# A decoder layer on one core: the expert choice of a head in three pieces, and merge gates by tanh

## The chip, the cores and the metric

The kernel runs on one core of one Trainium2 chip. The metric is the device time of one execution in microseconds (us): the median of repeated runs, and for one of them a hardware profile. Engines are named as in the profile: PE (TensorE; PEld its weight loads), DVE (VectorE), ACT (ScalarE), POOL (GpSimd), SP (SyncE, which here only issues DMAs). Lines (L1536) are lines of the kernel before.

## What is computed

One layer for 512 tokens of width 1024, all in float32. (1) RMSNorm, one input projection, three-branch sparse attention (8 heads) and a gMLP; the two branches are each projected to width 1024, multiplied by a sigmoid merge gate, summed, projected once more and added to the residual. (2) Cross-attention into 256 memory tokens. (3) PEER: 8 heads, each picks for every token 16 of 16384 single-neuron experts by product keys. (4) Final RMSNorm. The parts that the change touches:

```python
mg = jax.nn.sigmoid(merge_raw).reshape(B, S, N_BRANCHES, D)
y = mg[:, :, 0] * (o_nsa @ w_nsa_out) + mg[:, :, 1] * (o_gmlp @ w_gmlp_out)
h = h + y @ w_mix_out
...
half_s, half_i = lax.top_k(sc, PEER_TOPK)
cand_s = half_s[..., 0, :, None] + half_s[..., 1, None, :]
best_s, pos = lax.top_k(cand_s.reshape(...), PEER_TOPK)
gate = jax.nn.softmax(best_s, axis=-1)
a = gelu(jnp.einsum('btd,bted->bte', xc, peer_u[ec]))
out = jnp.einsum('bte,bted->btd', gc * a, peer_v[ec])
```

## The kernel before

Tokens go in four tiles of 128. **Stage 1** (`FIRST`, 0 to about 295 us) takes tile 0 through everything up to its PEER queries. **Stage 2** (about 295 to 985 us) runs two things side by side: the PEER part of tile 0, and for tiles 1 to 3 together (chunk 1) what stage 1 did for tile 0 (`SECOND`). **Stage 3** (985 us to the end) is the PEER part of tiles 1 to 3 and the final norms. Rows of the expert tables `peer_u` and `peer_v` are gathered from HBM by indirect DMAs that POOL issues (L720).

Stage 2 is 64 groups `G`, 8 heads `hd` times 8 groups `k`, each with two experts per token. In every group DVE makes two dots with gathered U rows (L1714) and, two groups later, adds two gathered V rows to `h` (L1734); ACT makes a gelu of the dots (L1374). The steps of `SECOND` are laid out ahead of time over the four quarters of each group by `interleaved()`; each engine's program runs its own share of a step there (`beside`), in this order on DVE: dot 0, quarter 0, add 0, quarter 1, dot 1, quarter 2, add 1, then the choice of experts if it is due, then quarter 3. A step is, for instance, one attention unit `att` (L951 scores on PE, L1536 mask and maximum on DVE, L1231 exponential on ACT, L969 transposes, L1239 copy, L961 product, L1551 sum on DVE), one merge-gate product `mg` (16 matmul records on L813, then L1292 on ACT), one block of the gated sum `y` (L1600 to L1605 on DVE), of the residual `mix` (L1615), of a norm (L1444 on DVE, L806 on PE) or of cross-attention `xa` (L1057, L1620, L1303, L1630, L1071). Engines run in order and are coupled by semaphores; the products of `SECOND` rotate through six PSUM banks, and PE takes a bank again when its reader has signalled (`free`).

For a head's choice, PE projects the queries (`project0`, L1089) at group `PROJECT_AT`, ACT copies them (L1326), PE makes the scores (`scores0`, L1097) at `SCORES_AT`, and ACT issues the DMA of the next head's weights (`next_head0`). At the end of group `TOPK_AT` DVE runs `topk`: the 16 best of each half (L1647 to L1659 on `sc_rest`), the 16 best of the 256 sums (L1670 to L1675), and the rows' numbers (L1677 to L1690). ACT's exponential `soft` (L1321) and DVE's `gate0` follow in the next group. In stage 3 the same function is called by `topk1`.

Of the kernel before, what the change touches and what calls it, by code (L numbers as in the profile page):

```python
# [10 lines left out]
ALU = mybir.AluOpType  # L11
# [27 lines left out]
N1 = NT - 1  # L39
# [17 lines left out]
HP_COPY_IN = {6: 1, 14: 2}  # L57
BESIDE_GROUPS = 62
EARLY_GATES = 6
PROJECT_AT, SCORES_AT, TOPK_AT = 1, 3, 4  # L60
LONG = ("kvc", "v", "vn", "vsw", "y", "mix", "xo", "t1")

UNITS = [(t, br, h) for t in range(NT) for br in (1, 2) for h in range(HEADS)]
# [289 lines left out]
def hybrid_block(nc, x, mem, gains, w_panels, w_gates, cmp_pe, cmp_b1, cmp_w2, ln_gb, ws_t, bs, peer_w,  # L353
                 peer_u, peer_v, out):
    ctx = ExitStack()
    with ctx:
# [224 lines left out]
        def free(ins, name):  # L581

            ins.then_inc(read_signal(name)[0], 1)
# [27 lines left out]
        def gate_of(ch, c, g):  # L611
            return sg1[c][:, g, :] if ch else sg0[:, c, g, :]
# [561 lines left out]
        def _(act):  # L1174
# [66 lines left out]
            def item(it):  # L1241
# [15 lines left out]
                elif key == "v":  # L1257
                    if ch and i == t0:

                        act.wait_ge(og_ready, t0)  # L1260
                    at_least(act, v_centred, i)
                    free(act.activation(gv[:], need(act, it), ACT.Gelu, accum_out=vsum[:, 0, i:i + 1]), it)
                elif key == "vn":
                    act.wait_ge(v_centred, t0 + n)
                    act.activation(vsum[:, 3, t0:t0 + n], vsum[:, 2, t0:t0 + n], ACT.Sqrt, bias=eps_col[:],
                                   scale=1.0 / GW).then_inc(v_std, 1)
                elif key == "hid":
                    lo, hi = CMP_COLS[ch]
                    act.wait_ge(small_loaded, 16 * 7)
                    src = need(act, it)  # L1270
                    for c in range(2):
                        dst = hidT[:, i, c, :].rearrange("p (g c) -> p g c", g=GROUPS)[:, :, lo:hi]
                        act.activation(dst, src[:, c * P:c * P + 2 * (hi - lo)].rearrange("p (g c) -> p g c", g=GROUPS),
                                       ACT.Gelu, bias=b1_sb[:, i, c:c + 1]).then_inc(hid_ready, 1)
                elif key == "u":
                    free(act.activation(uT[ch][:, i, :], need(act, it)[:, 0:w], ACT.Gelu), it)
                elif key == "c":
                    compressed(ch, i)
                elif key == "att":
                    attend(ch, i)  # L1280
                elif key == "ot":
                    src = need(act, it).rearrange("p (k n) -> p k n", k=4)
                    free(act.activation(oT[ch][:, :, own_cols(i)], src, ACT.Copy), it)
                elif key == "xk":
                    free(act.activation(xkT[:, i, :], need(act, it)[:, 0:MEM], ACT.Copy), it)
                elif key == "mg":
                    g = it[3]
                    src = need(act, (f"m{g}", ch, i))
                    if ch and i == EARLY_GATES and g == 0:

                        act.wait_ge(probs_ready, len(UNITS))
                    free(act.activation(gate_of(ch, i, g), src[:, 0:w], ACT.Sigmoid), (f"m{g}", ch, i))  # L1292
                elif key == "xq":
                    free(act.activation(xqT[ch][:, i, :], need(act, it)[:, 0:w], ACT.Copy), it)
                elif key == "xa":
                    if i < XH * n:
                        u = unit_no(ch, i)
                        src = need(act, ("xs", ch, i))
                        act.wait_ge(xnmax_ready, u)
                        if i >= 2:  # L1300

                            act.wait_ge(xp_ready, u - 2)
                        free(act.activation(xp[ch][:, i % 2, :], src[:, 0:MEM], ACT.Exp, bias=xst[:, 1, u - 1:u],  # L1303
                                            scale=XD_SCALE, accum_out=xst[:, 2, u - 1:u]), ("xs", ch, i))
                    if 2 <= i < XH * n + 2:
                        hd, t = divmod(i - 2, n)
                        src = need(act, ("xpt", ch, i - 2)).rearrange("p (m n) -> p m n", n=P)
                        if hd and t == 0:

                            need(act, ("xot", ch, hd - 1, 1))  # L1310
                        free(act.activation(xpT[ch][:, :, t * P:(t + 1) * P], src[:, 0:NM, :], ACT.Copy),
                             ("xpt", ch, i - 2))
# [53 lines left out]
            for G in range(ALL0):  # L1366
                hd, k = divmod(G, NG0)
                e = k * GE0
                if hd + 1 < PH and k == TOPK_AT + 1:
                    soft(hd + 1)  # L1370
                beside(BESIDE[G][0])
                beside(BESIDE[G][1])
# [65 lines left out]
        def _(dve):  # L1438
# [115 lines left out]
            def item(it):  # L1554
# [39 lines left out]
                elif key == "y":  # L1594
# [2 lines left out]
                    dve.wait_ge(mg_ready, 2 * (KD * ch + i) + 2)  # L1597
                    y = yT[ch][:, i, :]
                    src = need(dve, ("a", ch, i))
                    free(dve.tensor_tensor(y, src[:, 0:w], g0, ALU.mult), ("a", ch, i))  # L1600
                    src = need(dve, ("b", ch, i))
                    free(dve.tensor_tensor(g1, src[:, 0:w], g1, ALU.mult), ("b", ch, i))
                    was_read(dve, ("a", ch, i))
                    was_read(dve, ("b", ch, i))
                    dve.tensor_tensor(y, y, g1, ALU.add).then_inc(y_ready, 1)  # L1605
# [5 lines left out]
                elif key in ("mix", "xo"):  # L1611
                    part = h[:, t0 + it[3], i * 512:(i + 1) * 512]
                    if key == "mix":
                        dve.wait_ge(x_loaded[t0 + it[3]], 32 if ch else 16)
                    free(dve.tensor_tensor(part, need(dve, it), part, ALU.add), it)  # L1615
                elif key == "xa":
                    if i < XH * n:
                        u = unit_no(ch, i)
# [39 lines left out]
                    peer.join(n - 1)  # L1658
                    peer.step(dve.max_index(idx[:, 8:16], val[:, 8:16], rest))  # L1659

            def topk(q, slot, halves, ready, count, taken):


                at_least(dve, gate_ready, q)
                stand(dve, ready, count)
                top16([(halves(p), sc_rest[:, p, :], hv[:, p, :], hi[:, p, :]) for p in range(2)])
                peer.join()

                grid = [P, TOPK, TOPK]
                peer.link(dve.tensor_tensor(cand[:], hv[:, 0, :].unsqueeze(2).broadcast_to(grid),  # L1670
                                            hv[:, 1, :].unsqueeze(1).broadcast_to(grid), ALU.add))
# [1 line left out]
                top16([(cand[:].rearrange("p i j -> p (i j)"), cand_rest[:], best[:], pos[:])])  # L1673
                peer.join()
                dve.tensor_scalar(pst[:, 0:1], best[:, 0:1], -1.0, None, ALU.mult).then_inc(soft_bias, 1)  # L1675

                peer.step(dve.tensor_scalar(ij[:, 0, :], pos[:], 4, None, ALU.logical_shift_right))  # L1677
                peer.step(dve.tensor_scalar(ij[:, 1, :], pos[:], TOPK - 1, None, ALU.bitwise_and))
# [16 lines left out]
                peer.link(dve.reciprocal(pst[:, 2:3], pst[:, 1:2]))  # L1695
                dve.tensor_scalar(gate[:, slot, :], ex[:], pst[:, 2:3], None, ALU.mult).then_inc(gate_ready, 1)

            def topk0(hd):
                topk(hd, N1 + hd % 2, lambda p: bank[:, SCORES0, p * KEYS:(p + 1) * KEYS], scores0_done, hd + 1, hd - 1)

            def gate0(hd):
                topk_gate(hd, N1 + hd % 2)
# [3 lines left out]

            def topk1(b):
                i, hd = tile_head(b)
                topk(PICKS0 + b, b % N1, lambda p: scs[i][:, hd, p, :], sc_copied, 2 * hd + (1 if i < 2 else 2),
                     PICKS0 + b - N1 + 1)  # L1710

            def dots(u_rows, act_rows, e0, signal):
                for j in range(len(u_rows)):
# [28 lines left out]
                    elif it[0] not in ("q1", "s1"):  # L1742
                        item(it)

            topk0(0)
            for G in range(ALL0 + LAG0):
                hd, k = divmod(G, NG0)

# [3 lines left out]
                for j in range(GE0):  # L1752
# [7 lines left out]
                    if G < ALL0:  # L1760
                        if j == 0:
                            beside(BESIDE_DVE[G][1])
                if G >= ALL0:
                    continue
                if G == 0:
                    gate0(0)
                if hd + 1 < PH and k == TOPK_AT:
                    topk0(hd + 1)
                if hd + 1 < PH and k == TOPK_AT + 1:
                    gate0(hd + 1)  # L1770
                beside(BESIDE_DVE[G][3])

            def weigh1(g):
# [105 lines left out]
```

## Time and profile before

| | us |
|---|---|
| median of 3 runs (lowest, highest) | 1978.48 (1977.81, 1982.32) |
| the profiled execution | 1979.15 |
| span of its instructions | 1977.3 |
| PE busy | 1679.0 (85%) |
| DVE busy | 1227.0 (62%) |
| POOL busy | 1033.4 (52%) |
| ACT busy | 575.7 (29%) |
| DMA | 656.89 MB, mean 332 GB/s |

Busy times are sums over the span. The profiled execution took 1.85 us more than the span of its instructions. In a timeline row stand: start and length in us, engine, line, operation, output<-inputs, shape, how many instructions the row merges, and in brackets how long the engine was idle before it and who ended that. `<-issue` means that nothing that the profile shows ended the wait.

### The profile page before, as it was taken

What the parts mean: (1) busy time and instruction counts of PE and PEld (TensorE: products, weight loads), DVE (VectorE), ACT (ScalarE), POOL (GpSimd) and SP (SyncE); (2) the same over time, 40 slices, a digit from 0 to 9 for tenths busy, and PEclk for the clock granted to TensorE, in tenths of its full rate; (3) what the DMA queues carried; (4) which work ended last, traced back from release to release, by engine and by line L of the source; (5) the groups of instructions that cost most, each with busy time, mean ns of one, the idle gap of its engine ahead of it and who ended that gap; (6) DMA issues with size and microseconds to landing.
All of it is one profiled execution on the core that took longest, in us unless ns stands there. A gap on an engine that the chain in (4) does not pass through costs nothing.

```text
span 1977.3 us, 19098 instructions
## 1 busy us (share of the span) xinstructions
PE 1679.0 (85%) x6064; PEld 1020.3 (52%) x6064; DVE 1227.0 (62%) x3103; ACT 575.7 (29%) x1263; POOL 1033.4 (52%) x1072
## 2 busy tenths in 40 slices
PE   7999989899898997878689999778777687787776
PEld 7989867676565666657334444333333233333332
DVE  1123126777878677677676665776667666776664
ACT  2264211134576303422122222322222222212221
POOL 0000005535343444336577777577777777777773
PEclk9799999889798998988899999898889989989898
DMA  9435638878676788677799999999999999999995
GB/s 383 175 137 222 220 127 328 326 289 291 223 242 206 287 336 301 232 248 238 267 420 420 420 420 420 419 419 419 419 420 419 420 420 419 418 419 419 420 420 241
DMA packets 165843, 656.89 MB, mean 332 GB/s; under 512 B 18672, under 2 KB 18928, under 8 KB 152944
## 3 DMA queue, kind: packets, MB, share of 16 engines
q0 software_dynamic: 147456, 536.94, 69.6%
q1 hardware_dynamic: 17136, 109.31, 14.3%
q10 hardware_dynamic: 1152, 9.44, 1.2%
q8 instruction: 49, 0.80, 0.2%
q14 instruction: 50, 0.41, 0.1%
HBM read 653.51 MB, written 2.10 MB: 332 GB/s over the span
## 4 chain that ended last, share of the span: by engine, by line
DMA 18%; DVE 12%; PE 11%; POOL 7%; issue 3%; ACT 2%; DVEq 0%; POOLq 0%; SPq 0%; ACTq 0%
DMA V<-peer_v_dram,row_no 11%; PE bank L1157 8%; DMA U<-peer_u_dram,row_no 6%; DVE U L1714 6%; POOL U L720 4%; POOL V L720 3%; PE bank L1107 3%; ACT diag L1349 0%; DMA pw<-peer_w_dram 0%; DVE hot L1683 0%; DVE hot L1685 0%; DVE sel L1687 0%; DVE hi L1659 0%; ACT L1321 0%; DVE sc_rest L1652 0%
## 5 line engine op out<-in xcount | busy, mean ns | idle before, releaser
L1157 PE MATMUL bank<-V,diag 128*128 128x512 f32 x1520 | 734.7, 640 | 178.9 <-DMA V<-peer_v_dram,row_no 178.9
L720 POOL DMA_INDIRECT U<-peer_u_dram,row_no x512 | 513.9, 1004 | 341.0 <-DVE dot L1714 215.3
L720 POOL DMA_INDIRECT V<-peer_v_dram,row_no x512 | 505.7, 988 | 288.5 <-DVE h L1734 141.1
L1157 PEld LDWEIGHTS bank<-V,diag 128*128 128x128 f32 x1520 | 303.2, 204 | 598.3 <-issue 355.8
L1714 DVE CUSTOM_DVE_ANT_0 U<-U,bank 128x1024 f32<-128x1024 f32 x384 | 445.5, 1216 | 138.3 <-DMA U<-peer_u_dram,row_no 138.2
L813 PE MATMUL bank<-hnT,W 128*128 128x128 f32 (+1 forms) x960 | 229.9, 400 | 6.2 <-DMA W<-w_panels_dram 5.4
L813 PEld LDWEIGHTS bank<-hnT,W 128*128 128x128 f32 x960 | 154.5, 203 | 70.7 <-issue 16.7
L1714 DVE CUSTOM_DVE_ANT_0 U<-U,hp 128x1024 f32<-128x1024 f32 x128 | 156.0, 1220 | 24.6 <-DMA U<-peer_u_dram,row_no 24.5
L1396 ACT ACTIVATE gel<-dot 128x4 f32<-128x4 f32 x96 | 19.6, 205 | 496.8 <-DVE dot L1714 496.8
L1734 DVE SCALAR_TENSOR_TENSOR h<-V,wgt,h 128x1024 f32<-128x1024 f32 x128 | 163.7, 1279 | 0.3
L725 POOL COPY row_no<-eidx 128x16 uint32<-128x16 uint32 x32 | 9.5, 297 | 269.4 <-DVE eidx L1690 269.2
L1349 ACT ACTIVATE diag<-ident,wgt 128x128 f32<-128x128 f32 x380 | 121.3, 389 | 82.5 <-PE bank L1157 69.5
L1107 PE MATMUL bank<-hnX,pw 128*128 128x384 f32 x256 | 93.1, 520 | 18.5 <-DMA pw<-peer_w_dram 15.4
L1107 PEld LDWEIGHTS bank<-hnX,pw 128*128 128x128 f32 x256 | 51.6, 204 | 59.8 <-DMA pw<-peer_w_dram 17.7
L1719 DVE TENSOR_TENSOR wgt<-gel,gate 128x4 f32<-128x4 f32 (+1 forms) x160 | 26.4, 165 | 84.7 <-ACT gel L1396 84.6
L1374 ACT ACTIVATE gel<-dot 128x2 f32<-128x2 f32 x64 | 13.0, 203 | 192.0 <-DVE dot L1714 191.7
L823 PE MATMUL bank<-W,yT 128*128 128x256 f32 x256 | 58.6, 392 | 5.3 <-DVE yT L1605 5.3
L961 PEld LDWEIGHTS bank<-vsw,pt 128*128 128x128 f32 x320 | 43.4, 202 | 32.0 <-issue 30.7
L1536 DVE CUSTOM_DVE_ANT_0 sm<-bank,causal 128x128 f32<-128x128 f32 (+3 forms) x64 | 31.1, 486 | 45.3 <-PE bank L951 45.3
L823 PEld LDWEIGHTS bank<-W,yT 128*128 128x128 f32 x256 | 50.1, 197 | 13.2 <-DVE yT L1605 6.1
L961 PE MATMUL bank<-vsw,pt 128*128 128x64 f32 x320 | 51.4, 295 | 3.2 <-issue 3.2
L1374 ACT ACT_TABLE_LOAD x42 | 53.9, 1283 | 0.8
(211 smaller groups left out, 1922.8 us busy)
## 6 DMA issues: line engine op xcount, KB each, us to landing
W<-w_panels_dram SPq DMA_DIRECT2D x84, 1024.0 KB, 7.1
pw<-peer_w_dram SPq DMA_DIRECT2D x8, 1152.0 KB, 8.6
pw<-peer_w_dram ACTq DMA_DIRECT2D x8, 1152.0 KB, 8.3
U<-peer_u_dram,row_no POOLq DMA_INDIRECT x512, 7.7
V<-peer_v_dram,row_no POOLq DMA_INDIRECT x512, 7.7
h<-x_dram SPq DMA_DIRECT2D x7, 512.0 KB, 8.2
gain<-gains_dram SPq DMA_DIRECT2D x7, 512.0 KB, 11.2
out_dram<-hp SPq DMA_DIRECT2D x4, 512.0 KB, 6.3
```

The costliest lines, as they stand in the source:

```text
L720: pool.indirect_dma_start(dst, None, table, bass.IndirectOffsetOnAxis(ap=row_no[:, slot, e:e + 1], axis=0)).then_inc(signal, 16)
L813: mm = pe.matmul(dst, w(k), act(k), start=(k == 0), stop=(k == k_tiles - 1))
L823: mm = pe.matmul(dst[:, n * 256:(n + 1) * 256], act(k), w[:, k, :], start=(k == 0), stop=(k == KD - 1))
L961: mm = pe.matmul(dst[:, 0:DK], pt[ch][:, (u - u0) % 3, kb * P:(kb + 1) * P], vsw[:, kb, br - 1, g * DK:(g + 1) * DK], start=(kb == 0), sto ...
L1107: mm = pe.matmul(bank[:, PROJ1, 0:N1 * P], pw[:, k, p * P:(p + 1) * P], hnX[1][:, k, :], start=(k == 0), stop=(k == KD - 1))
L1157: mm = pe.matmul(bank[:, OUT1[i] + n, :], diag1[:, g % 2, j, :], V1[g % VG][:, j, n * 512:(n + 1) * 512], start=(k == 0 and j == 0), stop= ...
L1349: ins = act.activation(diag[:, slot, j, :], ident[:], ACT.Copy, scale=wgt[:, e0 + j:e0 + j + 1])
L1374: act.activation(gel[:, e:e + GE0], dot[:, e:e + GE0], ACT.Gelu).then_inc(gelu0_done, 1)
L1536: free(dve.tensor_tensor_reduce(out=sm[ch][:, i % 3, 0:w], in0=src[:, 0:w], in1=causal[:, (3 - t) * P:(3 - t) * P + w], scale=1.0, scalar= ...
L1714: ins = dve.tensor_tensor_reduce(out=u_rows[j], in0=u_rows[j], in1=act_rows, scale=1.0, scalar=0.0, op0=ALU.mult, op1=ALU.add, accum_out=d ...
L1719: dve.tensor_tensor(wgt[:, es], gel[:, es], gate[:, slot, es], ALU.mult).then_inc(signal, 1)
L1734: dve.scalar_tensor_tensor(out=h[:, 0, :], in0=V0[:, G % VG0, j, :], scalar=wgt[:, e:e + 1], in1=h[:, 0, :], op0=ALU.mult, op1=ALU.add).th ...
```

## The change

Merge gates: ACT writes tanh(x/2) where it wrote sigmoid(x). As sigmoid(x) = (tanh(x/2) + 1) / 2, DVE adds 1 before each of the two products of `y`, and the half is taken where the mixing product is added to `h`. Expert choice in stage 2: `topk` is cut into `best_halves`, `best_pairs` and `pick_rows`. The first runs at the end of group 3, the second in the middle of group 4 behind quarter 1, the third at the end of group 4; projection, scores and the weights' DMA move one group ahead; `soft` and `gate0` stay in group 5. In stage 3 the three run one behind the other as before.

```diff
-PROJECT_AT, SCORES_AT, TOPK_AT = 1, 3, 4
+PROJECT_AT, SCORES_AT, TOPK_AT = 0, 2, 3
...
-                    free(act.activation(gate_of(ch, i, g), src[:, 0:w], ACT.Sigmoid), (f"m{g}", ch, i))
+                    free(act.activation(gate_of(ch, i, g), src[:, 0:w], ACT.Tanh, scale=0.5), (f"m{g}", ch, i))
...
-                if hd + 1 < PH and k == TOPK_AT + 1:
+                if hd + 1 < PH and k == TOPK_AT + 2:
                     soft(hd + 1)
...
-                    free(dve.tensor_tensor(y, src[:, 0:w], g0, ALU.mult), ("a", ch, i))
+                    free(dve.scalar_tensor_tensor(out=y, in0=g0, scalar=1.0, in1=src[:, 0:w], op0=ALU.add,
+                                                  op1=ALU.mult), ("a", ch, i))
                     src = need(dve, ("b", ch, i))
-                    free(dve.tensor_tensor(g1, src[:, 0:w], g1, ALU.mult), ("b", ch, i))
+                    free(dve.scalar_tensor_tensor(out=g1, in0=g1, scalar=1.0, in1=src[:, 0:w], op0=ALU.add,
+                                                  op1=ALU.mult), ("b", ch, i))
...
                     if key == "mix":
                         dve.wait_ge(x_loaded[t0 + it[3]], 32 if ch else 16)
-                    free(dve.tensor_tensor(part, need(dve, it), part, ALU.add), it)
+                        free(dve.scalar_tensor_tensor(out=part, in0=need(dve, it), scalar=0.5, in1=part, op0=ALU.mult,
+                                                      op1=ALU.add), it)
+                    else:
+                        free(dve.tensor_tensor(part, need(dve, it), part, ALU.add), it)
...
-            def topk(q, slot, halves, ready, count, taken):
+            def best_halves(q, halves, ready, count):
                 at_least(dve, gate_ready, q)
                 stand(dve, ready, count)
                 top16([(halves(p), sc_rest[:, p, :], hv[:, p, :], hi[:, p, :]) for p in range(2)])
+            def best_pairs():
                 peer.join()
...
                 dve.tensor_scalar(pst[:, 0:1], best[:, 0:1], -1.0, None, ALU.mult).then_inc(soft_bias, 1)
+            def pick_rows(slot, taken):
                 peer.step(dve.tensor_scalar(ij[:, 0, :], pos[:], 4, None, ALU.logical_shift_right))
...
                         if j == 0:
                             beside(BESIDE_DVE[G][1])
+                            if hd + 1 < PH and k == TOPK_AT + 1:
+                                topk0(hd + 1, 1)
...
-                if hd + 1 < PH and k == TOPK_AT:
-                    topk0(hd + 1)
-                if hd + 1 < PH and k == TOPK_AT + 1:
+                if hd + 1 < PH and k == TOPK_AT + 2:
                     gate0(hd + 1)
+                if hd + 1 < PH and k in (TOPK_AT, TOPK_AT + 1):
+                    topk0(hd + 1, 2 * (k - TOPK_AT))
                 beside(BESIDE_DVE[G][3])
```

## Rows read from the trace of the kernel before

**Rows 1.** Windows: length, busy us (count) of PE, PEld, DVE, ACT, POOL; PEclk; DMA.

```profile
105.00:183.00 78.00, 76.43 (x504) 68.12 (x504) 21.73 (x94) 50.25 (x99) 0.00 (x0) 1.00 0.40 152
290.00:985.00 695.00, 610.93 (x2631) 432.63 (x2630) 501.00 (x1171) 248.26 (x458) 311.85 (x278) 0.90 0.76 271
985.00:1977.00 992.00, 801.92 (x1779) 348.11 (x1777) 659.79 (x1703) 236.06 (x620) 717.28 (x779) 0.93 1.00 411
```

**Rows 2.** Waits of PE in stage 2 (290 to 985 us): total, times, longest, us.

```profile
PE bank L806 <- DVE xn L1444: 12.0, 1, 12.0
PE bank L813 <- issue: 7.0, 4, 4.1
PE bank L951 <- DVE nmax L1536: 6.5, 1, 6.5
PE bank L1071 <- DVE xpn L1630: 6.0, 3, 2.3
PE bank L1020 <- DVE nmax L1536: 5.1, 1, 5.1
```

**Rows 3.** Timeline of DVE around the choice in group 20.

```profile
505.09 0.42 DVE L1536 CUSTOM_DVE_ANT_0 sm<-bank,causal 128x256 f32<-128x256 f32 x1 [4.66 <-PE bank L951]
...
507.22 0.49 DVE L1647 MAX8 hv<-bank 128x8 f32<-128x128 f32 x2
...
509.71 0.42 DVE L1670 TENSOR_TENSOR cand<-hv 128x256 f32<-128x256 f32 x1
...
512.70 0.17 DVE L1677 TENSOR_SCALAR ij<-pos 128x16 uint32<-128x16 uint32 x1
...
515.48 0.43 DVE L1536 CUSTOM_DVE_ANT_0 sm<-bank,causal 128x256 f32<-128x256 f32 x1
```

**Rows 4.** Timeline of DVE, group 28, then group 52.

```profile
588.50 0.69 DVE L1536 CUSTOM_DVE_ANT_0 sm<-bank,causal 128x512 f32<-128x512 f32 x1 [3.09 <-PE bank L951]
...
856.67 0.42 DVE L1620 TENSOR_REDUCE xst<-bank 128x1 f32<-128x256 f32 x1 [5.73 <-PE bank L1057]
```

**Rows 5.** Windows at the choices in groups 12, 20 and 44 (columns of rows 1).

```profile
420.00:438.00 18.00, 18.00 (x88) 11.79 (x86) 16.85 (x51) 10.34 (x16) 6.41 (x6) 1.00 0.91 336
511.00:524.00 13.00, 7.94 (x25) 5.36 (x26) 12.23 (x46) 5.71 (x17) 2.77 (x3) 0.53 0.45 153
760.00:778.00 18.00, 7.38 (x39) 6.32 (x37) 17.48 (x49) 9.20 (x15) 8.05 (x6) 0.81 0.91 343
```

**Rows 6.** Timeline of PE: one gate product twice.

```profile
496.71 7.72 PE L813 MATMUL bank<-hnT,W 128*128 128x384 f32 x16
...
543.05 5.33 PE L813 MATMUL bank<-hnT,W 128*128 128x384 f32 x16
```

**Rows 7.** Line L1097 (scores): who ended its engine's idle time before it: us, times.

```profile
  ACT pq L1326: 1.1, 2
```

**Rows 8.** Groups of ACT by line: busy us, mean ns; idle before, its releaser.

```profile
L1292 ACT ACT_TABLE_LOAD x25 | 32.1, 1283 | 0.5
...
L1292 ACT ACTIVATE sg<-bank 128x128 f32<-128x128 f32 (+1 forms) x32 | 12.3, 384 | 47.8 <-PE bank L813 47.6
```

**Rows 9.** Timeline, stage 1, PE and ACT around two gate steps.

```profile
129.10 0.26 ACT L1239 ACTIVATE pt<-bank 128x128 f32<-128x128 f32 x1
129.38 1.28 ACT L1292 ACT_TABLE_LOAD   x1
129.46 0.41 PE L961 MATMUL bank<-vsw,pt 128*128 128x64 f32 x2 [0.55 <-issue]
...
131.00 1.35 PE L823 MATMUL bank<-W,mnT 128*128 128x256 f32 x5 [1.02 <-ACT sg L1292]
```

**Rows 10.** Instructions of `h`: duration ns min/median/max, first and last start, forms.

```profile
L1444 DVE SCALAR_TENSOR_TENSOR xn<-h,sums,gain x8: 1284/1285/1285, 8.8 to 781.2; 128x1024 f32<-128x1024 f32 x8
...
L1779 DVE TENSOR_TENSOR h<-bank,h x3: 1210/1211/1224, 1341.5 to 1970.0; 128x1024 f32<-128x1024 f32 x3
```

**Rows 11.** Timeline of DVE, first dot of group 40.

```profile
725.95 1.23 DVE L1714 CUSTOM_DVE_ANT_0 U<-U,hp 128x1024 f32<-128x1024 f32 x1 [6.47 <-DMA U<-peer_u_dram,row_no]
```

More of the change, by code:

```diff
@@ L1696, in topk_gate, with topk0 @@
                 dve.tensor_scalar(gate[:, slot, :], ex[:], pst[:, 2:3], None, ALU.mult).then_inc(gate_ready, 1)
-            def topk0(hd):
-                topk(hd, N1 + hd % 2, lambda p: bank[:, SCORES0, p * KEYS:(p + 1) * KEYS], scores0_done, hd + 1, hd - 1)
+            def topk0(hd, piece):
+                if piece == 0:
+                    best_halves(hd, lambda p: bank[:, SCORES0, p * KEYS:(p + 1) * KEYS], scores0_done, hd + 1)
+                elif piece == 1:
+                    best_pairs()
+                else:
+                    pick_rows(N1 + hd % 2, hd - 1)
             def gate0(hd):
@@ L1708, in topk1 @@
                 i, hd = tile_head(b)
-                topk(PICKS0 + b, b % N1, lambda p: scs[i][:, hd, p, :], sc_copied, 2 * hd + (1 if i < 2 else 2),
-                     PICKS0 + b - N1 + 1)
+                best_halves(PICKS0 + b, lambda p: scs[i][:, hd, p, :], sc_copied, 2 * hd + (1 if i < 2 else 2))
+                best_pairs()
+                pick_rows(b % N1, PICKS0 + b - N1 + 1)
             def dots(u_rows, act_rows, e0, signal):
@@ L1743, in beside @@
                         item(it)
-            topk0(0)
+            for piece in range(3):
+                topk0(0, piece)
             for G in range(ALL0 + LAG0):
```

## The prediction

> **What bounds the kernel now.** I read the windows first. Stage 3 moves 411 GB/s with the DMA engines at a share of 1.00 for 992 us [rows 1]. The change leaves the order of its work alone, so I take it as a block that starts when stage 2 ends; only what makes stages 1 and 2 shorter counts. In both PE has the largest busy time: 76.43 of 78.00 us in the attention of stage 1, 610.93 of 695.00 in stage 2 [rows 1]. So an edit on ACT or DVE is worth the time for which it makes PE wait, no more.
>
> The second view is therefore PE's own waits in stage 2. Those of 12.0, 6.5 and 5.1 us, the longest of 4.1 and two of the three for `xpn`, 2.3 each at most, fall into groups in which DVE chooses a head's experts: 32.3 us [rows 2]. Third, DVE's timeline through one choice: it starts at 507.22 and the next attention step starts at 515.48, so 8.26 us; the cuts of the change lie at 509.71 and 512.70, which makes pieces of 2.49, 2.99 and 2.78 us [rows 3]. Seven heads are chosen this way in stage 2, in groups 4, 12, 20, 28, 36, 44 and 52.
>
> **The cut into pieces.** The tempting sum is that those 32.3 us go away. I don't make it, because the change takes no work off DVE. In the old order the whole choice stands before quarter 3 of group 4; in the new one all three pieces still stand before that quarter. Whatever comes behind them starts earlier only if pieces 1 and 2 fall where DVE stood idle. So for each head the gain is the idle time of DVE between the end of group 3 and the old start of the choice, as far as the pieces put ahead of that idle time fill it (the first 2.49, the first two 5.48).
>
> - Group 20: DVE waits 4.66 us for PE's scores L951 ahead of the step at 505.09 [rows 3]. That step is in quarter 2, so two pieces (5.48) stand ahead of it: all 4.66 are filled, the step slips by 0.82, and the one at 515.48 comes 4.66 earlier. PE's wait of 6.5 us ends with it. Gain 4.66.
> - Group 28: 3.09 us idle, but in quarter 0, with only the first piece ahead: gain 2.49, off PE's wait of 5.1 [rows 2, 4].
> - Group 52: 5.73 us idle in quarter 1, again one piece ahead [rows 4]. At most 2.49. At least nothing: the second piece (2.99) now stands ahead of cross-attention step 10, whose exponential leads to PE's product that waited 4.1. I take 2.49, since PE's waits for `xpn` come behind the whole choice [rows 2].
> - Group 44: nothing. PE's 12.0 us is for a norm behind the choice, and between 760 and 778 DVE is busy 17.48 of 18.00 us [rows 5]: the pieces only change places.
> - Groups 12, 36 and 4: nothing. Around the choice in group 12 PE is busy 18.00 of 18.00 us at a clock of 1.00 [rows 5]: DVE's stall is hidden under queued products. Group 36 has the same pattern, and in group 4 lies none of the waits named above. Were that cover gone, each of the three could gain what the first two pieces can fill, 5.48 us at most, and lose nothing, as no work is added.
>
> Together 9.64 us. What the pieces delay by 2.49 to 5.48 us are steps of quarter 3 of group 3 and of quarters 0 to 2 of group 4. Where PE runs a gate product meanwhile (5.33 to 7.72 us [rows 6]) they hide; elsewhere DVE is what PE waits for anyway, and its end is in the sum.
>
> **What moves along.** PE's projection and scores, ACT's copy and the weights' DMA on ACT's queue all go one group ahead together, so every distance between them stays. Scores wait for ACT's copy of the query: that row has 1.1 us for PE and its weight loads together, in 2 waits [rows 7]. The bound for a new wait is one gate product that ACT stands behind, 7.72; I take 0. The DMA has five groups until its use, as before. SP has nothing moved past it. POOL takes the picks at the head's end and they are signalled at the end of group 4 as before: 0. ACT's exponential now finds its input ready; none of PE's waits names it: 0.
>
> **The gates.** Today ACT loads a table 25 times for the sigmoid, 1283 ns each [rows 8]. No row shows a tanh, so the bounds are none of these loads gone and all of them, with the reloads behind them. On the path the difference is small. A load is issued while ACT waits for PE's product, and ACT's idle time ahead of the gates is 47.6 us over both chunks [rows 8]: in stage 2 the loads lie under that wait and I give 0. In stage 1 ACT runs late. The load at 129.38 delays a gate, and PE stands 1.02 us for it; 0.55 us before that it waited for the copy at 129.10, which was late from the same backlog [rows 9]. So 0 to 1.57 us; I take 1.57, as ACT is busy 50.25 of 78.00 us there and loses loads all along the stretch [rows 1].
> The Trainium skill (ScalarE: Activation LUTs, Table sets: the hidden batching unit) lists tanh in the set of the exponential, so by it a gate between two exponentials needs no load. That page's budget for a switch, about 2.66 us with a drain, makes a load cost about twice the row's 1.28 us, an estimate that would leave the sum as it is where loads lie under a wait; the row decides.
>
> **New operations on DVE.** Two products of `y` and the add of `mix` become scalar_tensor_tensor. Of 1024 columns, the nearest rows give 1285 ns against 1211 for the plain form [rows 10], 74 ns more; these are narrower, so 0 to 74 ns each. Of them only the last block of `y` and the last `mix` of both chunks are on the path: 6 x 0.074 = 0.44 us at most, which I take. The others lie under PE's products.
>
> **Sum.** 1.57 + 9.64 - 0.44 = 10.77 us off the profiled execution's 1979.15: 1968.4. That execution was 0.67 above the median 1978.48, so I say 1968. Own range: with no gain from the gates and group 52, 6.7 us, 1972.4; with no price for the new operations and one gate product back at full clock (7.72 against 5.33, 2.39), 13.6, 1965.5.
>
> **Rivals.**
> 1. *The clock comes back too (0.11).* From 511 to 524, around PE's wait, the granted clock is 0.53, near the lower of its two levels (1.2 and 2.4 GHz) [rows 5]. If the shorter wait keeps it up at the three groups that gain, 3 x 2.39 = 7.2 more: 1961. Against: DVE is busy 12.23 of 13.00 us there, so PE may only wait faster.
> 2. *All the waits go (0.07).* 32.3 in place of 9.64: 1946. Against: DVE's 17.48 of 18.00 us in group 44 [rows 5].
> 3. *The gain is given back at group 40 (0.22).* There DVE waits 6.47 us for gathered U rows [rows 11]. If they land when the DMA queue has emptied, and not a fixed time after their issue, up to 6.47 of what was won before is lost: 1974.9, within what a measurement can tell from no change. Against: what fills the queue is itself released by the same steps, so it should move along.
> 4. *Slower: the clock falls oftener (0.10).* Three short stops of DVE per head in place of one long: if at two of them PE now pauses for the next step and the clock drops, a gate product costs 2.39 more. At 7 heads 14 x 2.39 = 33.5, less 10.8: 2002. Five such stretches eat the gain. For: the low clock followed a wait of 6.5 us. Against: from 420 to 438 a whole choice passes with the clock at 1.00.
> The Trainium skill (TensorE: Matmul & The Clock Gate, A second HAM failure mode: psum-queue depth-cycling) tells of a kernel in which frequent micro-idles between matmul groups made the clock oscillate: it speaks for this rival.
>
> That tanh brings loads of its own is the lower bound above, inside the forecast: 1970.
>
> **Numbers.** Forecast 0.50, rivals 0.11, 0.07, 0.22, 0.10. About 0.3% (5.9 us) can be told from no change. Faster by more: the forecast but for its edge, 0.48, with rivals 1 and 2: 0.66. Slower: rival 4, 0.10. The rest, 0.24, is the same. The range leaves out rivals 2 and 4 (0.17): from 1959, rival 1 with its spread, to 1979, where rival 3 meets the weak end of the forecast. Since most of the chance lies on one side, 1965.5 to 1972.4 is the likeliest case's own.
>
> **What would show it.** Right: no table load on the gate's line; PE's waits of 1.02 and 0.55 gone; in group 20 DVE's 4.66 us of idle filled and PE's 6.5 down to about 2; in group 28 5.1 down to 2.6; the 12.0 us for the norm still there; stage 3 as long as before. Wrong: the 12.0 us gone (rival 2); group 40's wait grown by as much as was won (rival 3); more stretches at the low clock in stage 2 than before (rival 4).

## The result and the profile after

| | before | changed |
|---|---|---|
| median of 20 runs, us | 1983.46 | 1978.59 |
| lowest, highest | 1977.81, 1985.14 | 1973.79, 1980.67 |
| the profiled execution | 1979.15 | 1973.79 |

The ratio is 0.9978, 95% interval 0.9969 to 0.9986: 4.4 us less (0.0022 of 1983.46), where 10.8 were forecast. (The ratio is not the quotient of the two medians, which is 0.9975.) The median of before lies 5 us above that of the three runs which the prediction started from. The runs of the kernel before spread over 7 to 12 us within one set, so effects are compared by ratios to runs of the kernel before on the same chip, and single traces only for where time goes.

The stages of the changed kernel, columns as in [rows 1]:

```profile
105.00:183.00 78.00, 77.31 (x516) 69.06 (x515) 21.34 (x94) 29.02 (x84) 0.00 (x0) 1.00 0.43 166
290.00:980.00 690.00, 613.72 (x2622) 433.03 (x2621) 499.00 (x1169) 214.43 (x433) 311.58 (x275) 0.90 0.77 274
980.00:1972.00 992.00, 802.40 (x1779) 347.91 (x1777) 659.81 (x1703) 236.06 (x620) 717.45 (x779) 0.93 1.01 411
```

Stage 3 is as long and as full as in [rows 1], 992 us at 411 GB/s. In the attention of stage 1 ACT is busy 29.02 us where it was 50.25, and PE 77.31 where it was 76.43.

The waits of PE from 270 to 980 us, as in [rows 2]:

```profile
...
PE bank L806 <- DVE xn L1445: 11.7, 1, 11.7
PE bank L813 <- issue: 8.9, 4, 5.6
PE bank L877 <- DMA W<-w_panels_dram: 5.9, 1, 5.9
PE bank L1089 <- DMA pw<-peer_w_dram: 5.1, 1, 5.1
...
PE bank L1071 <- DVE xpn L1637: 3.6, 2, 1.9
...
PE bank L1020 <- DVE nmax L1537: 1.5, 1, 1.5
...
PE bank L951 <- DVE nmax L1537: 1.3, 1, 1.3
```

The wait of 11.7 for the norm stayed, as forecast. The 6.5 and 5.1 for the attention steps L951 and L1020 fell to 1.3 and 1.5, where about 2 and 2.6 were forecast. In group 52 one of the waits for `xpn` is gone (6.0 in all before, now 3.6), but the product that waited 4.1 us ahead of them now waits 5.6. The wait for a weight panel (L877, behind the choice of group 4) was 5.2 before; it comes back below. The row of L1089 is new: PE waits 5.1 us for the weights of a query projection. Where it stands, in PE's timeline of the changed kernel:

```profile
273.66 3.81 PE L1089 MATMUL bank<-hnX,pw 128*128 128x128 f32 x32 [0.83 <-ACT hnX L1201]
277.94 0.71 PE L1097 MATMUL bank<-pw,pq 128*128 128x128 f32 x4 [0.47 <-ACT pq L1327]
283.73 6.12 PE L1089 MATMUL bank<-hnX,pw 128*128 128x128 f32 x32 [5.08 <-DMA pw<-peer_w_dram]
289.68 10.49 PE L813 MATMUL bank<-hnT,W 128*128 128x384 f32 x32
```

and in that of the kernel before:

```profile
281.56 0.71 PE L1097 MATMUL bank<-pw,pq 128*128 128x128 f32 x4 [0.47 <-ACT pq L1326]
282.11 15.65 PE L813 MATMUL bank<-hnT,W 128*128 128x384 f32 x48
297.59 3.73 PE L1089 MATMUL bank<-hnX,pw 128*128 128x128 f32 x32
```

Before, head 1's projection stood 15.65 us of products behind head 0's scores. Now it stands right behind them. Its weights go into the same buffer that those scores read, so ACT issues their DMA only when the scores are done:

```profile
278.69 0.38 ACTq L1333 DMA_DIRECT2D pw<-peer_w_dram  x1
```

It lands 5.0 us later, and PE waits for it. After the wait the 32 matmuls take 6.12 us in place of 3.73: the granted clock from 282 to 288 us is 0.50, the lower of its two levels (1.2 and 2.4 GHz). Together 5.08 + 2.39 = 7.5 us.

DVE's steps behind the first pieces, groups 20, 28 and 52, and the first dot of group 40:

```profile
503.65 0.40 DVE L1537 CUSTOM_DVE_ANT_0 sm<-bank,causal 128x256 f32<-128x256 f32 x1
...
589.07 0.69 DVE L1537 CUSTOM_DVE_ANT_0 sm<-bank,causal 128x512 f32<-128x512 f32 x1 [0.28 <-PE bank L951]
...
723.44 1.22 DVE L1730 CUSTOM_DVE_ANT_0 U<-U,hp 128x1024 f32<-128x1024 f32 x1 [6.60 <-DMA U<-peer_u_dram,row_no]
...
853.62 0.42 DVE L1627 TENSOR_REDUCE xst<-bank 128x1 f32<-128x256 f32 x1 [3.40 <-PE bank L1057]
```

The idle 4.66, 3.09 and 5.73 us of [rows 3, 4] are 0, 0.28 and 3.40: filled by 4.66, 2.81 and 2.33, where 4.66, 2.49 and 2.49 were forecast. Group 40 waits 6.60 where it was 6.47 [rows 11], so nothing was given back there.

ACT's groups of the exponential's line and of the gate's:

```profile
L1231 ACT ACT_TABLE_LOAD x18 | 23.1, 1283 | 0.3
...
L1293 ACT ACTIVATE sg<-bank 128x128 f32<-128x128 f32 (+1 forms) x32 | 12.2, 382 | 69.2 <-PE bank L813 69.2
```

The 25 loads on the gate's line [rows 8] are gone, and none took their place; of the 30 that the exponential had behind gates and gelus 18 are left. The new operations of DVE cost nothing. Changed kernel, up to 985 us:

```profile
L1601 DVE SCALAR_TENSOR_TENSOR yT<-sg,bank 128x384 f32<-128x384 f32 x8 | 4.4, 546 | 9.9 <-PE bank L813 9.9
```

and before:

```profile
L1600 DVE TENSOR_TENSOR yT<-bank,sg 128x384 f32<-128x384 f32 x8 | 4.4, 551 | 11.6 <-PE bank L813 11.6
```

### The profile page after: what moved, and what is told of

Read it like the earlier page. It is cut to its first block, busy times and chain, and to the rows that moved or that the text cites. A ratio compares the mean times of both kernels' runs of the same rounds, so it can differ in the third digit from the quotient of the medians.

```text
span 1972.1 us, 19055 instructions
## 1 busy us (share of the span) xinstructions
PE 1678.7 (85%) x6064; PEld 1020.7 (52%) x6064; DVE 1225.7 (62%) x3103; ACT 519.4 (26%) x1220; POOL 1035.5 (53%) x1072
## 4 chain that ended last, share of the span: by engine, by line
DMA 18%; DVE 11%; PE 11%; POOL 7%; issue 3%; ACT 2%; DVEq 0%; POOLq 0%; SPq 0%; ACTq 0%
DMA V<-peer_v_dram,row_no 12%; PE bank L1157 8%; DVE U L1730 6%; DMA U<-peer_u_dram,row_no 5%; POOL U L720 4%; POOL V L720 3%; PE bank L1107 2%; DMA pw<-peer_w_dram 0%; ACT diag L1350 0%; DVE hot L1693 0%; DVE hot L1695 0%; DVE sel L1697 0%; ACT L1322 0%; DVE h L1750 0%; DVE hi L1666 0%
## 5 line engine op out<-in xcount | busy, mean ns | idle before, releaser
L823 PE MATMUL bank<-W,yT 128*128 128x256 f32 x256 | 57.6, 387 | 5.2 <-DVE yT L1608 5.2
L823 PEld LDWEIGHTS bank<-W,yT 128*128 128x128 f32 x256 | 49.4, 194 | 12.8 <-DVE yT L1608 6.0
L877 PE MATMUL bank<-blk,W 128*128 128x14 f32 (+1 forms) x256 | 46.3, 349 | 5.9 <-DMA W<-w_panels_dram 5.9
## 6 DMA issues: line engine op xcount, KB each, us to landing
gain<-gains_dram SPq DMA_DIRECT2D x7, 512.0 KB, 11.7
```

What stands on the lines that cost most here:

```text
L823: mm = pe.matmul(dst[:, n * 256:(n + 1) * 256], act(k), w[:, k, :], start=(k == 0), stop=(k == KD - 1))
L877: mm = pe.matmul(cols_c, w[k // 8][:, k % 8, c * P:(c + 1) * P], blk[:, i, k, :, lo:hi], start=(k == 0), stop=(k == BLOCK // 2 - 1))
```

## The experiments

"Ratio" is always to the kernel before, with its 95% interval; each row has 6 to 20 runs. A difference of two ratios carries both intervals, so it is known to some 0.002 (4 us).

| run | what differs | ratio |
|---|---|---|
| the change | | 0.9978 (0.9969, 0.9986) |
| split_project1 | changed kernel, all projections at group 1 | 0.9958 (0.9941, 0.9974) |
| head1_late | changed kernel, head 1's projection at group 1 | 0.9936 (0.9918, 0.9954) |
| old_project0 | before, projections at group 0 | 1.0061 (1.0045, 1.0077) |
| old_whole_at3 | before, whole choice one group earlier | 1.0035 (1.0017, 1.0053) |
| old_tanh | before, tanh | 0.9962 (0.9948, 0.9976) |
| tanh_stage1 | before, tanh in stage 1 alone | 1.0001 (0.9987, 1.0015) |
| tanh_stage2 | before, tanh in stage 2 alone | 0.9972 (0.9959, 0.9985) |
| split_alone | changed kernel, sigmoid | 1.0041 (1.0026, 1.0056) |
| split_head1_late | the same, head 1's projection at group 1 | 0.9997 (0.9985, 1.0009) |
| cut_3_4 | tanh, cut for heads 3 and 4 alone | 0.9936 (0.9918, 0.9954) |
| cut_others | tanh, cut for the other heads | 0.9972 (0.9958, 0.9985) |
| cut_3_4_early_6 | cut_3_4, head 6 chosen earlier | 0.9892 (0.9874, 0.9909) |

**Head 1's weights.** First the cost taken away, and put into the old kernel:

```diff
 # split_project1, on the changed kernel
-PROJECT_AT, SCORES_AT, TOPK_AT = 0, 2, 3
+PROJECT_AT, SCORES_AT, TOPK_AT = 1, 2, 3
 # old_project0, on the kernel before
-PROJECT_AT, SCORES_AT, TOPK_AT = 1, 3, 4
+PROJECT_AT, SCORES_AT, TOPK_AT = 0, 3, 4
 # head1_late, on the changed kernel, for PE and ACT
-                if hd + 1 < PH and k == PROJECT_AT:
+                if hd + 1 < PH and k == (PROJECT_AT if hd else 1):
```

> The changed kernel with the projection of the next head at group 1, as before the change (scores 2, first piece 3 stay). Theory A (the step missing in the prediction is head 1: its projection now stands right behind head 0's scores, and its weights are not there; 5.1 us of wait and 2.4 us of clock): that wait is gone and the time is 7.5 us below the changed kernel's, about 12 us below before, ratio 0.993 to 0.995; if the low clock that follows at 326 and 372 us was its doing too, up to 16 below, 0.992. Rival B (the loss between 283 and 420 us comes from the pieces of the choice in the first head's groups): the wait is gone but the 7.5 us are lost elsewhere, about 5 us below before, ratio 0.997 to 0.998.

> The kernel before with one number changed: the projection at group 0 in place of 1, the choice whole in group 4, sigmoid. Theory A: PE waits 4 to 6 us for head 1's weights, and the time is 5 to 8 us above before, ratio 1.0025 to 1.004. Rival B: the wait hides in a slack that before has at its start of stage 2, ratio 1.000.

> The changed kernel with the projection of head 1 alone back at group 1; the other heads project at group 0 as in the change, two groups ahead of their scores. Theory A (only head 1's weights are late, and a projection one group ahead of the scores makes PE wait for ACT's copy, 5.2 us in 5 waits in the run with all projections at group 1): no wait for head 1's weights, at most one wait of 3 us for the copy, 5 to 8 us below the changed kernel, ratio to before 0.993 to 0.9955 and not above that of the run with all at group 1. Rival (the other heads' early projections cost too): no better than the run with all at group 1, 0.996 or more.

With the projection at 0 and nothing else changed, the old kernel shows the same wait and loses 0.61%, some 12 us. That is more than the 5 to 8 us expected. Its trace is 7.3 us late behind the wait and 9.0 at 355 us; where the rest lies stays open.

```profile
287.11 6.07 PE L1089 MATMUL bank<-hnX,pw 128*128 128x128 f32 x32 [5.15 <-DMA pw<-peer_w_dram]
```

In split_project1 the wait is gone, but the ratio of 0.9958 lies above theory A's range and below rival B's: half of the wait's worth comes back, in PE's waits of that run from 290 to 985 us:

```profile
PE bank L1097 <- ACT pq L1327: 4.8, 4, 3.0
```

Scores one group behind the projection wait for ACT's copy, which stands at the end of ACT's group. The prediction's sentence that "every distance between them stays" held in the change; here it does not. With head 1 alone moved back, both are avoided:

```profile
295.47 3.73 PE L1089 MATMUL bank<-hnX,pw 128*128 128x128 f32 x32
305.31 0.71 PE L1097 MATMUL bank<-pw,pq 128*128 128x128 f32 x4 [0.95 <-ACT pq L1327]
```

The projection takes 3.73 us without a wait. The change loses 0.9978 - 0.9936 = 0.0042 of the time, 8.3 us, by head 1; in the pair with sigmoid it is 1.0041 - 0.9997 = 0.0044, 8.7 us.

**Tanh.** On the kernel before, the activation, the two products and the add of `mix` of the change, for both chunks or for one (`ch`):

```diff
-    free(act.activation(gate_of(ch, i, g), src[:, 0:w], ACT.Sigmoid), (f"m{g}", ch, i))
+    if ch == 0:                      # tanh_stage1; old_tanh: always; tanh_stage2: ch == 1
+        ins = act.activation(gate_of(ch, i, g), src[:, 0:w], ACT.Tanh, scale=0.5)
+    else:
+        ins = act.activation(gate_of(ch, i, g), src[:, 0:w], ACT.Sigmoid)
+    free(ins, (f"m{g}", ch, i))
 ...                                  # the two products and the add of mix alike
```

> The kernel before with the gates by tanh and nothing else. Theory: 1.6 to 2.5 us gained in stage 1, where PE no longer waits for ACT's gate at 129 and 131 us, and nothing in stage 2: ratio 0.9987 to 0.9995. Rival (the loads gone from ACT in stage 2 count as well): some 1 us more at each of several gates, 5 us or more below before, ratio 0.9975 or less.

> The kernel before with tanh for tile 0 alone (stage 1), sigmoid for tiles 1 to 3. Theory F (in stage 1 tanh gives the 1.6 to 2.5 us of the waits at 129 and 131 us; the rest of its gain is in stage 2): 1.5 to 2.5 us below before, ratio 0.9985 to 0.9995, and the runs still lie in two clusters some 6 us apart. Rival G (all of tanh's gain is stage 1 and what follows from starting stage 2 earlier): ratio 0.996 to 0.997.

> The kernel before with tanh for tiles 1 to 3 alone (stage 2). Theory F (the reload of the exponential's table behind a sigmoid stands ahead of an attention step; at 536 us it makes PE wait 1.0 us and in the slower cluster the clock falls there for 13.7 us): the slower cluster is gone, 4 to 7 us below the median of before, ratio 0.9965 to 0.998, PE's wait at 536 us 0.3 us. Rival G: nothing, 1.000.

> The kernel before, unchanged, for a second profile: its runs lie in two clusters, near 1978 and near 1984 us, and the profile shown is of the lower. If this execution falls into the upper one, its trace shows in which stage the 5 to 6 us lie; the clock's low stretches of stage 1 and 2 are what I expect to differ, the waits not.

Tanh alone gives 0.38%, 7.5 us, as the rival of that run had it, and nearly all of it in stage 2 (0.28%), where the prediction had put 0. In stage 1 the waits at 129 and 131 us go and the trace is 1.4 us early there; the ratio shows nothing, and its interval still holds the forecast 1.57. Where stage 2 gains is seen in the traces. ACT, kernel before:

```profile
525.73 1.28 ACT L1292 ACT_TABLE_LOAD   x1
529.94 0.49 ACT L1292 ACTIVATE sg<-bank 128x384 f32<-128x384 f32 x1 [2.93 <-PE bank L813]
530.45 1.28 ACT L1231 ACT_TABLE_LOAD   x1
531.75 0.51 ACT L1231 ACTIVATE pr<-sm,nmax 128x256 f32<-128x256 f32 x1
```

ACT, tanh_stage2:

```profile
530.33 0.49 ACT L1293 ACTIVATE sg<-bank 128x384 f32<-128x384 f32 x1 [4.24 <-PE bank L813]
531.42 0.51 ACT L1231 ACTIVATE pr<-sm,nmax 128x256 f32<-128x256 f32 x1 [0.60 <-DVE nmax L1540]
```

The sigmoid's own load is over 2.93 us before its product is there: here it is hidden, as the prediction said. The load behind it, back to the exponential's table, is not: it stands between the gate and the attention's exponential, with no product to wait for. From the gate's start to the exponential's are 1.81 us with it and 1.09 without. The steps that follow are short and take turns on ACT, DVE and PE, so that the delay of 0.7 us reaches PE a few steps later. PE, before:

```profile
536.52 0.63 PE L961 MATMUL bank<-vsw,pt 128*128 128x64 f32 x4 [1.03 <-issue]
```

PE, tanh_stage2:

```profile
536.20 0.63 PE L961 MATMUL bank<-vsw,pt 128*128 128x64 f32 x4 [0.32 <-issue]
```

And behind that wait of 1.03 us the clock can fall. Windows of the kernel before (the profile read for the prediction):

```profile
537.00:550.00 13.00, 13.00 (x62) 7.92 (x62) 10.88 (x34) 10.22 (x20) 6.43 (x6) 1.00 0.70 207
```

and of old_again, the same kernel in an execution of 1983.67 us:

```profile
537.00:550.00 13.00, 13.00 (x40) 8.42 (x41) 8.26 (x26) 8.01 (x19) 2.81 (x3) 0.50 0.52 155
```

The same wait, and in the second execution the clock at the lower level, with 40 matmuls where 62 were done: the gate product that starts at 543.05 in the first starts at 548.97 in the second. PE's wait at this step is 1.02 to 1.03 us in all seven profiles with sigmoid in stage 2 and 0.31 to 0.32 in all ten with tanh there. A low stretch of the clock begins at it in four of the seven (old_again, tanh_stage1, split_alone, split_head1_late) and in none of the ten. That is a cause shown in place. The runs fit it: none of the 12 of tanh_stage2 is above 1978.3 us, while 11 of the 23 of the kernel before on that chip are above 1982.7. That it makes up the whole 5.5 us (0.0028) is only argued. In stage 1 the same happens on a smaller scale. Behind the wait of 1.02 us at 131 us the 32 matmuls of L823 take 8.86 us in old_again and 7.17 in the kernel before; the granted clock from 131 to 134 us is 0.50 in old_again. Such a low stretch begins there in three of the seven profiles with sigmoid in stage 1 (old_again, old_project0, split_alone) and in none of the ten with tanh.

The Trainium skill (ScalarE: Activation LUTs, Table sets: the hidden batching unit) counts two loads for an exponential followed by a function of another set. The trace agrees in that it has a load at each change of function, at 525.73 and at 530.45. But the whole change back, from the gate's end at 530.43 to the exponential's start at 531.75, takes 1.32 us, where that page gives some 2.7 for one load.

**The cut.** Is it the place or the shortness of the pieces that gains, and at which heads?

```diff
 # old_whole_at3, on the kernel before
-PROJECT_AT, SCORES_AT, TOPK_AT = 1, 3, 4
+PROJECT_AT, SCORES_AT, TOPK_AT = 1, 2, 3
 # split_alone, split_head1_late: the changed kernel, head1_late, with sigmoid again (products and add too)
-    free(act.activation(gate_of(ch, i, g), src[:, 0:w], ACT.Tanh, scale=0.5), (f"m{g}", ch, i))
+    free(act.activation(gate_of(ch, i, g), src[:, 0:w], ACT.Sigmoid), (f"m{g}", ch, i))
 # cut_3_4, on the changed kernel: groups of project, scores, the three pieces and the gate
+CHOICE = {q: (0, 2, 3, 4, 4, 5) if q in (3, 4) else (1, 3, 4, 4, 4, 5) for q in range(1, PH)}
+CUT = (3, 4)
 ...                                  # every step of a choice runs at the group named here
 # cut_others: the same with
+CHOICE = {q: (1, 2, 3, 4, 4, 5) if q == 1 else (0, 2, 3, 4, 4, 5) if q in (2, 5, 6, 7) else (1, 3, 4, 4, 4, 5) for q in range(1, PH)}
+CUT = (1, 2, 5, 6, 7)
```

> The kernel before with the whole choice one group ahead (projection 1, scores 2, choice at the end of group 3, exponential and gate in group 4), not cut, sigmoid. Theory C (what gains is that the choice fills idle time of DVE that stood ahead of it; the cut itself is not needed): 4.66, up to 3.09 and up to 5.73 us in groups 20, 28 and 52, so 7 to 13 us below before, ratio 0.993 to 0.9965. Rival D (it is the shortness of the stops that gains): the one stop of 8.26 us makes PE wait one group earlier, ratio 0.999 to 1.003.

> The changed kernel with the gates by sigmoid again: the cut and the moves alone. Theory A with the prediction's sum (9.64 us from the cut, less 7.5 for head 1): 1 to 3 us below before, ratio 0.9985 to 0.9995. Rival E (nearly all of the gain is tanh's, as the run with tanh alone suggests): 0 to 5 us above before, ratio 1.000 to 1.0025.

> The cut and the moves alone (sigmoid), head 1's projection back at group 1. Theory A with the prediction's sum: the 9.64 us of the cut without the price of head 1, ratio 0.994 to 0.9965. Rival E: 3 to 5 us below before at most, ratio 0.9975 or more.

> Tanh, and the choice cut and moved for heads 3 and 4 alone (groups 20 and 28); every other head as before the change. Theory H (the per-head terms of the prediction hold, 4.66 and 2.49 us, and the other heads pay for the cut with 2 to 3 us and head 1 with 7.5): 6 to 8 us below the run with tanh alone, ratio to before 0.992 to 0.9935, below the changed kernel with head 1 late by 1 to 3 us. Rival (the gain of the cut is given back behind group 28 whatever is done): as tanh alone, 0.996.

> Tanh, and the cut for heads 1, 2, 5, 6 and 7 (head 1's projection at group 1), heads 3 and 4 as before the change. Theory H (the cut gains in groups 20 and 28 alone; in the other groups it pushes steps of DVE that PE stands behind, by 1 to 3 us in all): 0 to 3 us above the run with tanh alone, ratio to before 0.9955 to 0.998. The prediction's own sum for these heads: 2.49 us gained in group 52 and nothing lost, ratio 0.995. Rival (the gain of the cut is spread over all heads): 0.9935 or less.

The whole choice one group earlier is slower, 0.35%: outside both ranges, nearer to rival D's. It does not test theory C alone, since it puts the scores one group behind the projection, as split_project1 does. PE's waits of old_whole_at3 from 290 to 985 us:

```profile
PE bank L1097 <- ACT pq L1326: 6.3, 4, 3.0
```

That is nearly as much as the 7 us lost. What the place does by itself is read from the gate products on PE ahead of a choice and behind it, between which every kernel runs the same matmuls. Around group 28, kernel before:

```profile
582.09 5.33 PE L813 MATMUL bank<-hnT,W 128*128 128x384 f32 x16
...
610.37 7.21 PE L813 MATMUL bank<-hnT,W 128*128 128x384 f32 x16
```

in pieces, split_head1_late:

```profile
587.86 5.33 PE L813 MATMUL bank<-hnT,W 128*128 128x384 f32 x16
...
613.65 7.35 PE L813 MATMUL bank<-hnT,W 128*128 128x384 f32 x16
```

whole and one group earlier, old_whole_at3:

```profile
589.13 5.33 PE L813 MATMUL bank<-hnT,W 128*128 128x384 f32 x16
...
621.60 6.95 PE L813 MATMUL bank<-hnT,W 128*128 128x384 f32 x16
```

From start to start 28.28, 25.79 and 32.47 us. The pieces gain 2.5 us; the block of 8 us, which now stands in a row of attention steps, costs 4.2, with the granted clock from 598 to 622 us at 0.56 where it is 0.79 in the other two. The same distance is 28.29 with tanh alone and 25.78 in cut_3_4. Around group 20 it is 27.04, 21.38 and 23.88 us in the three kernels: there the whole block gains too.

So in group 28 the shortness matters, and in group 20 the idle time is enough. Cut for heads 3 and 4 alone, the choice gives 0.9962 - 0.9936 = 0.0026 over tanh alone, 5.2 us, where the prediction's two terms make 7.15; the 6 to 8 us expected were just missed. PE at the two steps with tanh alone:

```profile
514.24 1.19 PE L951 MATMUL bank<-kwT,qT 64*128 64x256 f32 x2 [6.46 <-DVE nmax L1536]
...
603.26 1.09 PE L1020 MATMUL bank<-ident,otok 128*128 128x128 f32 x4 [5.12 <-DVE nmax L1536]
```

and with the cut there:

```profile
506.64 1.19 PE L955 MATMUL bank<-kwT,qT 64*128 64x256 f32 x2 [2.03 <-DVE nmax L1541]
...
593.31 1.09 PE L1024 MATMUL bank<-ident,otok 128*128 128x128 f32 x4 [1.47 <-DVE nmax L1541]
```

The waits fall by 4.43 and 3.65 us, but short waits ahead of these steps grow, so that from gate product to gate product 3.5 us (25.75 to 22.22) and 2.5 us are gained, beside 4.66 and 2.49 forecast. Cut for the five other heads, the kernel loses 0.9972 - 0.9962 = 0.0010, 2 us, where 2.49 were forecast as a gain in group 52; the intervals overlap, so it is no gain rather than a sure loss. In group 52 nothing is won: from the first transposes of `xpn` (L1071) to the first of `hp` (L806) PE takes 117.2 us, and 117.0 with tanh alone. Something is lost in group 4. PE behind that choice with tanh alone:

```profile
354.58 13.86 PE L877 MATMUL bank<-blk,W 128*128 128x48 f32 x64 [5.24 <-DMA W<-w_panels_dram]
```

and in cut_others:

```profile
353.21 13.86 PE L881 MATMUL bank<-blk,W 128*128 128x48 f32 x64 [7.32 <-DMA W<-w_panels_dram]
```

This wait is 5.04 to 5.24 us in the eight profiles in which head 1 is chosen whole in group 4, and 5.86 to 7.97 in the nine in which its choice is cut or moved. In cut_others the panel's DMA is issued at 345.92 and three of POOL's gathers are issued until it lands; with tanh alone it is issued at 349.37, and two are. That the gathers, which DVE's steps release, come earlier and slow the panel is a reading that no run tests.

With sigmoid left in, the cut with head 1 mended gives 0.6 us, with an interval that holds none: its trace gains 5.7 us at group 20 and gives 5.6 back at the clock's fall near 537 us. With head 1 as in the change (split_alone) it is 0.41% slower than before, outside both expected ranges. So tanh is worth 0.0061 to 0.0063, some 12 us, on the cut kernels and 7.5 on the old one: the terms are not independent, and why is open beyond the fall of the clock that both profiles of the cut with sigmoid show.

**A better version.** The norms behind the choice of group 44 [rows 5] take PE's longest wait in stage 2. Ahead of them, in group 41 of cut_3_4, DVE waits 6.24 us for PE:

```profile
731.81 0.69 DVE L1623 SCALAR_TENSOR_TENSOR h<-bank,h 128x512 f32<-128x512 f32 x1 [6.24 <-PE bank L827]
```

So head 6 is chosen there, whole, and its projection moves with it, from group 41 to group 38:

```diff
-CHOICE = {q: (0, 2, 3, 4, 4, 5) if q in (3, 4) else (1, 3, 4, 4, 4, 5) for q in range(1, PH)}
+CHOICE = {q: (0, 2, 3, 4, 4, 5) if q in (3, 4) else (-2, 0, 1, 1, 1, 2) if q == 6 else (1, 3, 4, 4, 4, 5) for q in range(1, PH)}
```

> The run before it, and head 6's choice, whole, three groups earlier: at the end of group 41, ahead of a step for which DVE waited 6.2 us, in place of group 44, where three norms stand behind it and PE waits 12 us. Theory C for this head (the block fills 6.2 us of idle time and leaves the chain to the norms): PE's wait falls from 12 to 4 to 6 us, and the time by 5 to 8 us more, ratio 0.988 to 0.991. Rival (as when all heads were moved whole: PE waits at the new place instead): no less than the run before it.

PE's waits, cut_3_4_early_6, from 290 to 985 us:

```profile
PE bank L810 <- DVE xn L1449: 7.6, 2, 6.8
```

From 12.0 to 7.6 us in two waits, not down to the 4 to 6 expected; the time falls by 0.9936 - 0.9892 = 0.0044, some 8.7 us. Median 1960.06 (1957.64 to 1962.45), ratio 0.9892: 21 us below the kernel before. The wait for the norm is only part of it. PE's wait for `yT` ahead of the mixing products falls from 4.47 to 1.31 us, and a wait behind the norm (L865) grows from 1.89 to 4.92. In cut_3_4 head 6's projection, 3.73 us of PE, stood among the very products that DVE waited for, and that wait has fallen from 6.24 to 2.66 us before the choice begins. So how much the moved projection gains and how much the moved choice is not separated; nor was the choice tried in pieces here.

**The changed kernel's own spread.**

> The changed kernel, unchanged, for a second profile: nine of its 20 runs lie between 1973.8 and 1977.2 us and eleven between 1978.5 and 1980.7, and the profile is the lowest of all. Expected: PE's 5 us for head 1's weights as in the first profile, the clock not low at 536 us; if this execution is of the upper group, the difference is more time at the low clock behind that wait or at another place of stage 2.

> As the run before it, for a third profile: the wait for head 1's weights in each, and the place at which the executions differ.

Both (1976.43 and 1976.95 us) show PE's wait of 5.0 to 5.1 us for head 1's weights, and neither a fall of the clock at 537. They differ from the first in the length of low stretches that all three have, for one at 600 us. First profile, windows:

```profile
600.00:613.00 13.00, 11.52 (x43) 7.68 (x43) 11.64 (x31) 7.43 (x15) 5.62 (x7) 0.74 0.59 179
```

changed_again:

```profile
600.00:613.00 13.00, 11.52 (x33) 7.02 (x32) 10.77 (x30) 7.43 (x15) 5.89 (x6) 0.61 0.60 183
```

Neither reached the 1978.5 and more of eleven runs, so what those add stays open.

## Why the prediction was wrong, step by step

- **The base**: of the 10.6 us between 1968 and 1978.59, 5 are the start from three runs whose median was low; the rest is the effect.
- **What bounds the kernel**: right. Stage 3 kept its 992 us, and only what PE waits for in stages 1 and 2 counted.
- **The step that failed** stands in "What moves along": "The DMA has five groups until its use, as before." That holds for heads 2 to 7, whose weights are asked for a head ahead. Head 1's are asked for when head 0's scores are done, just ahead of group 0, and the projection was moved to right behind those scores. It was priced at 0 and costs 8.3 to 8.7 us by the ratios, 7.5 in place; no rival held it. Without it the change stands at 0.9936, some 12.7 us below before, where 10.8 were forecast.
- **The gates**: the mechanism was half read. In stage 2 the load ahead of a gate is hidden; the reload behind it is not, and at one step it makes PE wait 1.03 us in place of 0.32, after which the clock may fall. Forecast 1.57 us in all; measured 7.5, of which 5.5 in stage 2, priced at 0. "With the reloads behind them" stood among the bounds, but the range of the sum was made with stage 1 alone.
- **Groups 20 and 28**: right in mechanism, the idle time filled and PE's waits shorter; 7.15 forecast, 5.2 measured over tanh alone. In place group 28 gave the forecast 2.5 us and group 20 3.5 of 4.66.
- **Group 52 and the other heads**: 2.49 forecast; no gain measured (a loss of 2 us, within the intervals). In group 52 the risk that the prediction named and set at 0 came true: PE's product waits 5.6 us where it waited 4.1. Groups 4, 12 and 36 were to "lose nothing, as no work is added". That counted DVE's end, and not what it releases in between: in group 4 PE's wait for a weight panel, which the prediction did not look at, grows by 0.6 to 2.9 us.
- **Group 44**: right, 11.7 us of wait stayed. **New operations**: priced at 0.44, cost nothing (546 against 551 ns).
- **The rivals**: group 40 (rival 3) forecast 1974.9 us, nearer to the measured 1978.59 than the forecast was, by a mechanism that did not happen, 6.60 against 6.47 us. That was luck. Rival 1's clock did not come back at group 20: granted from 518 to 527 us is 0.50. Rival 2's waits did not all go (11.7 us). Rival 4 expected more low stretches from the cut; the granted clock of stage 2 is 0.90 in both kernels. The fall of the clock that matters here comes behind the sigmoid's reload, and tanh takes it away.

So the measured 4.4 us is a sum of larger terms of both signs: about 7.5 from tanh and 5 from heads 3 and 4, less 8 for head 1 and less 2 in the other heads. These make 2.4; the missing 2 us lie within the intervals, and the terms are not independent. By another pair the other heads cost nothing: cut_3_4 and head1_late are both at 0.9936.

## What to carry to other kernels

When a step moves in a repeating pattern, work out the first and the last repetition by themselves: the distance between a transfer's issue and its use is set there by the prologue, not by the period. A table load has two ends, the one ahead of the odd function and the reload behind it; ask of each what hides it. A block on a shared engine gains where that engine waits, but look at what stands behind the new place: one group earlier the same 8 us gained 3 at group 20 and cost 4 at group 28, where pieces gained 2.5. And ask what the moved step releases: gathers that start earlier may meet a transfer that another engine waits for.

## What was not expected of the hardware

One wait of 1.0 us in a chain of attention steps was followed by the granted clock at 1.00 in one execution and 0.50 in another of the same kernel, which cost the second 5.6 us in 13; with the wait at 0.32 us the fall was in none of ten profiles. Why the same wait is followed by either clock stays open. The scalar_tensor_tensor on a PSUM operand took 546 ns where the plain product took 551; the rows of other tiles, 1285 against 1211 [rows 10], did not carry over.
